# Gate matmuls over 128 rows, a new order of value chunks and of weight buffers in an eight-core decoder step

## The chip, the cores and the metric

The kernel runs on the 8 cores of one Trainium2 chip, one program on all of them. Every core computes 64 of the 512 prompt tokens (with six tokens ahead of them for the convolutions) and up to two sample tokens, 72 columns in all, and reads every weight itself; the cores exchange nothing. The metric is the device time of one execution, in microseconds, set by the slowest core.

## The reference

A two-layer decoder trunk with weights in fp32. Layer 0 has gated linear attention (GLA, 4 heads, gates through a matrix of rank 16) and retention (4 heads) behind one input and one output projection; layer 1 a short gated convolution; each is followed by a gated FFN with a convolution, and each of the four by a layer norm.

```python
z = x @ w_in
q_g, k_g, v_g, a_lr, r_g, q_r, k_r, v_r, g_r = split(z)
log_a = log_sigmoid(a_lr @ w_gate_up + b_gate) / GLA_TAU
o_g, s_gla = chunked_gated_linear_attention(q_g * GLA_DK ** -0.5, k_g, v_g, log_a, s_gla)
o_r, s_ret = chunked_gated_linear_attention(rotary(q_r), rotary(k_r) * RET_DK ** -0.5, v_r, log_g, s_ret)
y = concatenate([rms(o_g) * silu(r_g), group_norm(o_r) * silu(g_r)]) @ w_out
x = layer_norm(ALPHA * x + y)
x = layer_norm(ALPHA * x + conv_ffn(x))
```

## The kernel before

Keys and values of the attention layer are needed for the whole prefix, so each core projects all 512 tokens (four chunks `c` of 128) for `k_g`, `v_g`, `k_r`, `v_r`, and the 72 window columns alone for the queries and gates; this is called the mix stage. Two halves of `x`, tokens 0 to 255 (chunks 0 and 1) and 256 to 511, lie in `xp_lo` and `xp_hi`; window columns are in chunk 3. Behind it come the output projection, a normalisation, the FFN of layer 0, a normalisation, the short convolution, a normalisation, the second FFN and the last normalisation (`norm`, whose first instruction is L1473).

**Weights** come in 100 units of 1 MB (128 x 2048 fp32): 14 of the mix stage in the order `MIX` (L71), 4 of the output projection (14 to 17), then FFN, convolution, FFN. SP issues their loads in the order of their numbers (L541), each into a raw buffer; `wait_slot` (L513) holds it until the unit that had the buffer before is used up. There are 6 raw buffers in the mix stage and 9 from the FFN on; the three late ones lie on the memory of `xp_lo` and `xp_hi` (late buffer 6 on the first half of `xp_lo`, 7 on its second, 8 on the first half of `xp_hi`), and their first loads wait for all pieces (L519).

**Split.** Products are made in fp32r from high and low parts, three matmuls each (`products`, L618). ScalarE writes the high part (L994, five buffers, seven later), VectorE writes the rest in place over the raw data (L1208). Some units of the FFN's output (`PLAIN`) are used in fp32 as they are (L842).

**Order.** `mix_steps` (L223) writes out one list of steps, which TensorE, ScalarE and VectorE each walk through, doing their part: a piece (`pre` or `win`, one unit times one chunk or the window, 24 matmuls into one of three PSUM banks), the steps in between (`tree`, `state`, `turn_...`), and `split`, which says up to which unit parts are made. After the list the order of each engine is fixed in its own functions.

**Start.** TensorE runs 28 constant matmuls (L867), then low-rank pairs for the gates (L627) and piece 0, whose first half waits for `first_lo_made` and whose second for the rest of unit 0. **Gates**: during piece 3, `gates` (L674) and four `gate_pre` (L679) multiply `a_lr` by `up`, over 33 rows: 16 + 16 of the split rank and one of ones for the bias. `suffix` (L689, L690) sums gates over later tokens with 128 rows.

Of the kernel before, what the change touches and what calls it, by code (L numbers as in the profile page):

```python
# [27 lines left out]
P = 128  # L28
# [4 lines left out]
T = 512  # L33
# [8 lines left out]
NC = T // P  # L42
# [7 lines left out]
GH, GDK, DV, RH, RDK = 4, 64, 128, 4, 128  # L50
GG = GH * GDK // P
RANK = 16
# [9 lines left out]
RING, RING_LATE = 6, 9  # L62
HI, HI_LATE = 5, 7
AHEAD = 7
EARLY = 5
# [3 lines left out]

COLUMN = {"k_g": 256, "q_g": 0, "q_r": 1552, "k_r": 2064, "v_g": 512, "r_g": 1040, "g_r": 3088, "v_r": 2576}  # L70
MIX = [("k_g", 0), ("q_g", 0), ("q_r", 0), ("q_r", 1), ("v_g", 0), ("k_r", 0), ("v_g", 1), ("k_r", 1),  # L71
       ("r_g", 0), ("v_r", 0), ("r_g", 1), ("g_r", 0), ("g_r", 1), ("v_r", 1)]
A_LR = 1024
N_MIX = len(MIX)
N_MIXOUT = D // UC
# [6 lines left out]
U_FFN = [U_MIXOUT + N_MIXOUT, 0]  # L82
U_SC = U_FFN[0] + 3 * NQ
U_FFN[1] = U_SC + 4 * N_GROUPS
N_UNITS = U_FFN[1] + 3 * NQ
# [14 lines left out]
PLAIN = {ffn_out_units(l)[i] for l in range(DEPTH) for i in PLAIN_GROUPS}  # L100


def slots_of(few, many, again, units):

    first = sum(n < U_FFN[0] for n in units)
    old = [(first + i) % few for i in range(few)]
    late = old[:again] + list(range(few, many)) + old[again:]
    return {n: m % few if m < first else late[(m - first) % many] for m, n in enumerate(units)}


def unit_before(slots, n):

    return next((m for m in range(n - 1, -1, -1) if m in slots and slots[m] == slots[n]), None)
# [4 lines left out]
    return sum(slots[m] == slots[n] for m in slots if m <= n)  # L118


RAW_SLOT = slots_of(RING, RING_LATE, 2, list(range(N_UNITS)))
HI_SLOT = slots_of(HI, HI_LATE, HI, [n for n in range(N_UNITS) if n not in PLAIN])


def splits_up_to(n):
# [97 lines left out]
def mix_steps():  # L223

    def chunks(name):
        return [(name, j, c) for j in range(2) for c in range(NC)]

    order = [("k_g", 0, c) for c in range(NC)] + [("q_g", 0), ("q_r", 0), ("q_r", 1)]
    keys, values = chunks("k_r"), chunks("v_g")
    order += values[:2] + [p for pair in zip(values[2:], keys) for p in pair]  # L230
    order += [("r_g", 0), keys[-2], ("v_r", 0, 0), keys[-1], ("r_g", 1), ("v_r", 0, 1), ("g_r", 0), ("v_r", 0, 2), ("g_r", 1), ("v_r", 0, 3)]
    order += [("v_r", 1, c) for c in range(NC)]
    unit = {p: MIX.index(p[:2]) for p in order}
    end = {u: max(n for n, p in enumerate(order) if unit[p] == u) for u in range(N_MIX)}
    first = {u: min(n for n, p in enumerate(order) if unit[p] == u) for u in range(N_MIX)}
    after = {
        ("k_g", 0, 1): [("low_rank", 1), ("split", 3)],
        ("k_g", 0, 2): [("gates",), ("gates_pre",)],
        ("k_g", 0, 3): [("split", 4)],
        ("q_g", 0): [("split", 5), ("gates_ln",)],  # L240
        ("q_r", 1): [("gates_sum",), ("split", 6)],
        ("v_g", 0, 0): [("turn_kq",), ("split", 7), ("tree_diff",)],
        ("v_g", 0, 2): [("suffix",), ("prefix_keys",)],
        ("v_g", 0, 3): [("tree_exp",)],
        ("v_g", 1, 0): [("tree_mul", 0)],
        ("k_r", 0, 3): [("turn_ret", "q_r")],
        ("r_g", 1): [("turn_ret", "k_r")],
        ("v_r", 0, 1): [("turn_keys_g",), ("ret_scores",)],
        ("g_r", 0): [("gla_out",)],
        ("v_r", 0, 2): [("gla_norm",)],  # L250
        ("g_r", 1): [("gla_inc",)],
        ("v_r", 1, 0): [("turn_mix", 0)],
    }
    tree_at = order.index(("k_r", 0, 2))
    for n in range(2 * NC):
        after.setdefault(order[tree_at + n], []).insert(0, ("tree", n))
    states_from = {"v_g": order.index(("k_r", 0, 1)), "v_r": order.index(("r_g", 1))}
    steps = [("low_rank", 0), ("split", 2)]
    tail = []
    done = 7  # L260
    for n, p in enumerate(order):
        steps.append(("pre" if p[0][0] in "kv" else "win",) + p + (unit[p],))
        while tail and n >= states_from[tail[0][1]]:
            steps.append(tail.pop(0))
        if p[0][0] == "v":
            tail.append(("state",) + p)
        steps.extend(after.get(p, []))
        if n < len(order) - 1 and end[done - HI] < n and first.get(done, len(order)) - n <= EARLY:
            done += 1
            steps.append(("split", done))  # L270
    return steps + [("ret_begin", 0, 2)] + tail + [
        ("ret_begin", 2, RH), ("ret_out",), ("ret_norm",), ("split", U_FFN[0]), ("mix_out", 0), ("mix_out", 1), ("turn_mix", 1), ("mix_out", 2),
        ("split", U_FFN[0] + 1), ("mix_out", 3), ("ret_inc",)]


def build(nc, x_slots, x_rows, w_low, w_units, gate_up, vecs_in, tabs_in, masks_in, gla_in, ret_in, ln_rows, ret_rows, gla_row,
# [4 lines left out]
    def sem(name):  # L281
        if name not in made:
            made[name] = ctx.enter_context(nc.semaphore(name))
        return made[name]
# [5 lines left out]
    def sb(name, shape, dt=F32, offset=None):  # L290

        n = int(np.prod(shape[1:])) * (1 if dt == U8 else 4)
        o = at[0] if offset is None else offset
        if offset is None:
            at[0] += n + -n % 64
        assert at[0] <= base + room, (name, at[0] - base - room)
        return nc.alloc_sbuf_tensor_at(name, shape, dt, offset=o)
# [5 lines left out]
    with ctx:  # L303
# [14 lines left out]
        start = at[0]  # L318
# [11 lines left out]
        start = at[0]  # L330
        xp_raw = sb("xp_raw", [P, 2, KD, XHALF], F32, at[0])
        xp_lo, xp_hi = sb("xp_lo", [P, 2, KD, XHALF], F32R), sb("xp_hi", [P, 2, KD, XHALF], F32R)
        keys = at[0]
# [11 lines left out]
        mask_words = sb("mask_words", [P, LEVELS + 1, NT], F32, at[0])  # L345
        hm_hi, hm_lo = sb("hm_hi", [P, KD, NT], F32R), sb("hm_lo", [P, KD, NT], F32R)
        masks = sb("masks", [P, LEVELS + 1, NT], U8)
        up = sb("up", [2 * RANK + 1, GH * GDK])
        ones = sb("ones", [P, P])
        a_lr = sb("a_lr", [2 * RANK + 1, T])  # L350
        v_tok = sb("v_tok", [P, 3, 256])
        la_win, cum = sb("la_win", [P, GG, TP]), sb("cum", [P, GG, TP])
        gate_w = sb("gate_w", [P, GG, NT])
# [36 lines left out]
        ps = ctx.enter_context(nc.psum_tensor("ps", [P, 8, 512], F32))  # L390
# [29 lines left out]
        pieces = [s for s in STEPS if s[0] in ("win", "pre")]  # L420
        piece_no = {s: n for n, s in enumerate(pieces)}
        PROJ = 3
        STARTERS = 28
        piece_done = sem("piece_done")
# [35 lines left out]
                e.wait_ge(sem("last_made%d" % l), i + 1)  # L460


        used = [None] * N_UNITS
        for p, n in piece_no.items():
            used[p[-1]] = (piece_done, n + 1)
# [47 lines left out]
        def wait_slot(e, slots, n):  # L513

            before = unit_before(slots, n)
            if before is not None:
                e.wait_ge(*used[before])
            elif n >= U_FFN[0] and slots is RAW_SLOT:
                e.wait_ge(piece_done, len(pieces))  # L519
            elif n >= U_FFN[0]:  # L520
                e.wait_ge(sem("f_r_made"), NV)
                e.wait_ge(out_done, 2)

# [34 lines left out]
        @block.gpsimd  # L558
        def _(e):
            e.memset(a_lr[:, :], 1.0).then_inc(sem("a_cleared"), 1)  # L560
            e.dma_start(up[:, :], gate_up).then_inc(sem("up_loaded"), 16)
            e.memset(la_win[:, :, :], 0.0)
            e.memset(k_g[:, :, :], 0.0)
            e.memset(q_g[:, :, :], 0.0)
# [52 lines left out]
        def _(e):  # L617
# [6 lines left out]
            def low_pair(half, k):  # L624
# [4 lines left out]
                if half and k == KD - 1:  # L629
                    mm.then_inc(sem("low_summed"), 1)  # L630

            def piece(n, un, c0, n_rows):
                if n:
                    wait_split(e, un)
                if n >= PROJ:
                    e.wait_ge(piece_free[n % PROJ], n // PROJ)
                wh, wl = parts(un, KD)
                for k in range(KD):
                    if n in (0, 2) and k % XK == 0:
                        e.wait_ge(sem("x_split"), n + k // XK + 1)  # L640
                    if n == 0 and k % XK == 0:
                        if k == 0:
                            e.wait_ge(sem("low_split"), 1)
                        for kk in range(k, k + XK):
                            low_pair(0, kk)
                        if k == 0:
                            e.wait_ge(sem("first_lo_made"), 1)
                        else:
                            wait_split(e, un)
                    if n == 2 and k == XK:  # L650
                        for kk in range(XK, KD):
                            low_pair(1, kk)
                    if n == 2 and k < XK:
                        low_pair(1, k)
                    c = slice(c0 % XHALF, c0 % XHALF + n_rows)
                    mm = products(ps[0:n_rows, n % PROJ, 0:UC], xp_hi[:, c0 // XHALF, k, c], xp_lo[:, c0 // XHALF, k, c], wh[:, k, :], wl[:, k, :],
                                  k == 0, k == KD - 1)
                    if n == 3 and k == 0:
                        gates()
                    if n == 3 and 0 < k <= NC:  # L660
                        gate_pre(k - 1)
                mm.then_inc(piece_done, 1)
# [200 lines left out]
                    "turn_ret": turn_ret, "ret_scores": ret_scores, "turn_keys_g": turn_keys_g, "state": state, "gla_out": gla_out, "gla_inc": gla_inc,  # L863
                    "ret_begin": ret_begin, "ret_out": ret_out, "ret_inc": ret_inc, "turn_mix": turn_mix, "mix_out": mix_out}
            e.wait_ge(sem("ones_made"), 1)
            for i in range(STARTERS):
                e.matmul(ps[:, 7, 0:P], ones[:, :], ones[:, :], start=True, stop=True)  # L867
            for s in STEPS:
                if s[0] in todo:
                    todo[s[0]](*s[1:])  # L870
# [854 lines left out]
```

## Time and profile before

| | us |
|---|---|
| median of 3 runs | 438.4 (437.01 to 448.32) |
| the profiled execution | 440.14 |
| its span, slowest core (0) | 438.2 |
| its span, fastest core (6) | 432.2 |

PE is TensorE's matmuls, PEld its weight loads, DVE VectorE, ACT ScalarE, POOL GpSimd, SP the engine that issues loads. PEclk is the granted TensorE clock as a share of full speed. A matmul in fp32 is two records in the trace. Idle time of an engine that is not the bound costs nothing, and a stage is read by the engine or queue whose end the next stage waits for. Profile rows are of core 0 where no other core is named.

### The profile page before, as it was taken

The page shows a single profiled execution, that of the slowest core. Times are in us where ns is not written, and L with a number is a line of the kernel's source. Part 1 is how long each engine was busy: PE and PEld are TensorE (multiplying, and loading weights), DVE is VectorE, ACT ScalarE, POOL GpSimd, SP SyncE. Part 2 cuts the span into 40 slices and gives each one's busy share as a digit, 9 for nine tenths or more (in the row PEclk, how much of TensorE's full clock was granted, in tenths as well). Part 3 has the DMA queues.
Part 4 walks back from the last instruction along what each step waited for, and adds up shares of the span by engine and source line. Part 5 has one row for each costly group of instructions (what it writes and reads, how often), then busy time and mean ns, then how long its engine had stood idle before and what let it go on. Part 6 is the DMA issues. An engine that isn't in the chain of part 4 may idle for free.

```text
span 438.2 us, 6434 instructions; the slowest of 8 cores (432.2 to 438.2 us)
## 1 busy us (share of the span) xinstructions
PE 416.3 (95%) x2458; PEld 301.9 (69%) x2458; DVE 350.1 (80%) x642; ACT 264.7 (60%) x334; POOL 17.7 (4%) x35
## 2 busy tenths in 40 slices
PE   8899999999999999989999999999989999999993
PEld 8779999999999865656556554666755656556550
DVE  1545966687653689999998797989999999999965
ACT  2538532432435564798577767487745997687740
POOL 4000100000120000100000000000000000000000
PEclk9888999999999999999999999999999999999997
DMA  7996931330608999999999999999999999999600
GB/s 168 350 335 180 334 103 49 98 123 8 187 1 245 299 335 340 360 273 335 340 342 340 338 348 335 315 337 342 331 344 304 353 337 336 352 340 337 230 11 25
DMA packets 17712, 114.60 MB, mean 262 GB/s; under 512 B 2189, under 2 KB 2453, under 8 KB 5010
## 3 DMA queue, kind: packets, MB, share of 16 engines
q1 hardware_dynamic: 16306, 109.94, 76.2%
q0 software_dynamic: 1376, 4.26, 2.9%
q8 instruction: 19, 0.31, 0.3%
q14 instruction: 11, 0.09, 0.1%
HBM read 112.35 MB, written 1.84 MB: 261 GB/s over the span
## 4 chain that ended last, share of the span: by engine, by line
PE 53%; DVE 31%; DMA 11%; ACT 3%; issue 2%; SPq 0%; ACTq 0%; DVEq 0%
PE ps L620 14%; PE ps L622 13%; PE ps L621 13%; DVE w_lo L1208 12%; DMA w_raw<-w_units 7%; DVE late_lo L1208 6%; DMA late_raw<-w_units 4%; PE ps L842 4%; DVE x_tok L1486 1%; ACT w_hi L994 1%; DVE u L1522 1%; DVE xn L1482 1%; DVE u L1518 1%; PE ps L757 1%; PE ps L679 1%
## 5 line engine op out<-in xcount | busy, mean ns | idle before, releaser
L1208 DVE TENSOR_TENSOR w_lo<-w_raw,w_hi 128x2048 fp32r<-128x2048 f32 x57 | 129.0, 2285 | 25.7 <-ACT w_hi L994 25.7
L994 ACT ACTIVATE w_hi<-w_raw 128x2048 fp32r<-128x2048 f32 x57 | 108.4, 1914 | 22.2 <-DMA w_raw<-w_units 22.0
L620 PE MATMUL ps<-w_hi,xp_hi 128*128 128x256 f32 (+1 forms) x280 | 82.9, 296 | 1.7 <-DVE w_lo L1223 1.7
L621 PE MATMUL ps<-w_hi,xp_lo 128*128 128x256 f32 (+1 forms) x280 | 80.3, 287 | 0.0
L622 PE MATMUL ps<-w_lo,xp_hi 128*128 128x256 f32 (+1 forms) x280 | 80.3, 287 | 0.0
L620 PE MATMUL ps<-w_hi,x_hi 128*72 128x512 f32 (+1 forms) x140 | 54.7, 391 | 1.8 <-ACT u_tok L1139 1.1
L620 PEld LDWEIGHTS ps<-w_hi,xp_hi 128*128 128x128 f32 (+1 forms) x280 | 52.0, 186 | 5.3 <-issue 2.5
L622 PE MATMUL ps<-w_lo,x_hi 128*72 128x512 f32 (+1 forms) x148 | 55.6, 376 | 0.0
L621 PE MATMUL ps<-w_hi,x_lo 128*72 128x512 f32 (+1 forms) x140 | 53.2, 380 | 0.0
L621 PEld LDWEIGHTS ps<-w_hi,xp_lo 128*128 128x128 f32 (+1 forms) x280 | 52.2, 186 | 0.0
L622 PEld LDWEIGHTS ps<-w_lo,xp_hi 128*128 128x128 f32 (+1 forms) x280 | 52.1, 186 | 0.0
L1208 DVE TENSOR_TENSOR late_lo<-late_raw,w_hi 128x2048 fp32r<-128x2048 f32 x14 | 31.8, 2284 | 2.0 <-ACT w_hi L994 2.0
L994 ACT ACTIVATE w_hi<-late_raw 128x2048 fp32r<-128x2048 f32 x14 | 26.7, 1917 | 7.3 <-DMA late_raw<-w_units 7.3
L620 PEld LDWEIGHTS ps<-w_hi,x_hi 128*72 128x72 f32 x140 | 19.8, 141 | 14.4 <-issue 2.4
L1139 ACT ACTIVATE u_tok<-ps,tabs 72x512 f32<-72x512 f32 (+1 forms) x30 | 19.2, 648 | 15.6 <-PE ps L622 11.0
L620 PE MATMUL ps<-w_hi,h_hi 128*72 128x512 f32 x60 | 24.2, 403 | 4.6 <-DVE h_lo L1539 3.4
L620 PE MATMUL ps<-late_hi,x_hi 128*72 128x512 f32 (+1 forms) x76 | 28.5, 376 | 0.0
L622 PEld LDWEIGHTS ps<-w_lo,x_hi 128*72 128x72 f32 x148 | 20.9, 141 | 11.0
L1162 ACT ACTIVATE u<-ps,vecs 128x72 f32<-128x72 f32 x88 | 28.5, 403 | 0.0
L621 PE MATMUL ps<-late_hi,x_lo 128*72 128x512 f32 (+1 forms) x76 | 28.0, 369 | 0.0
L621 PEld LDWEIGHTS ps<-w_hi,x_lo 128*72 128x72 f32 x140 | 19.8, 141 | 11.2 <-issue 0.9
L622 PE MATMUL ps<-late_lo,x_hi 128*72 128x512 f32 (+1 forms) x68 | 25.9, 381 | 0.0
(254 smaller groups left out, 677.6 us busy)
## 6 DMA issues: line engine op xcount, KB each, us to landing
w_raw<-w_units SPq DMA_DIRECT2D x72, 1024.0 KB, 16.0
late_raw<-w_units SPq DMA_DIRECT2D x27, 1024.0 KB, 17.5
rows<-ln_rows POOLq DMA_DIRECT2D x8, 288.0 KB, 11.9
xp_raw<-x_slots SPq DMA_DIRECT2D x4, 512.0 KB, 10.7
w_raw<-w_units SPq DMA_DIRECT2D x2, 512.0 KB, 10.3
tabs<-tabs_in SPq DMA_DIRECT2D x1, 817.0 KB, 17.2
ret_new<-f_r POOLq DMA_DIRECT2D x1, 768.0 KB, 10.4
ss_r<-ret_in SPq DMA_DIRECT2D x1, 512.0 KB, 10.1
```

Of the source, the lines that this page charges most:

```text
L620: e.matmul(out, hi, wh, start=start, stop=False)
L621: e.matmul(out, lo, wh, start=False, stop=False)
L622: return e.matmul(out, hi, wl, start=False, stop=stop)
L679: mm = e.matmul(ps[:, 3 + c // 2, (c % 2) * 256:(c % 2) * 256 + 256], a_lr[:, c * P:(c + 1) * P], up[:, :], start=True, stop=True)
L757: mm = e.matmul(ps[:, 4, i * DV:(i + 1) * DV], kr_tok[:, c, i * RDK:(i + 1) * RDK], v, start=(c == 0 and i == 0), stop=(c == LAST), skip_g ...
L842: mm = e.matmul(ps[0:NT, ACCUM[i], :], h[:, kk + f, :], w[:, f, i * HALF:(i + 1) * HALF], start=kk + f == 0, stop=kk + f == NF - 1)
L994: e.activation(lead_of(n), raw(n), ACT.Copy).then_inc(hi_made, 1)
L1139: e.activation(u_tok[:, r % 4, 0:tiles * P], ps[0:NT, ROWS[r % 2], 0:tiles * P], ACT.Copy, scale=tab("is_token", NT)).then_inc(rows_copied, 1)
L1162: e.activation(u[:, i % 3, f, :], b[:, f, :], ACT.Identity, bias=vec("ffn_w%d" % l, 3 * NU + 4 * i + f), scale=vec("ffn_w%d" % l, 2 * NU + ...
L1208: e.tensor_tensor(low(n), raw(n), lead_of(n).bitcast(F32), ALU.subtract).then_inc(lo_made, 1)
L1482: link(e.scalar_tensor_tensor(xn[:, s], xn[:, s], ln_mean[:, 0:1], rows[:, 0, s], ALU.subtract, ALU.mult))
L1486: e.scalar_tensor_tensor(x_tok[:, s], xn[:, s], rstd[:, 0:1], rows[:, 1, s], ALU.mult, ALU.add).then_inc(sem("x_tok_made"), 1)
```

## The change

`up` and `a_lr` get 128 rows; `up` is cleared first (the rows of `a_lr` from 32 on are ones), so the gate matmuls run over 128 rows. Four constant matmuls are put between the low-rank pairs of piece 0 and its wait for the first weights. In `MIX`, `v_r` 1 changes place with `g_r` 1, and the pieces of `v_r` run in the order chunks 0 and 1 of both halves, then chunks 2 and 3. Raw and high-part buffers are handed out by written lists, and late buffers 6 and 8 wait only for the last piece that reads chunks 0 or 1 (`first_half_used`), 7 for all pieces.

The unit that each load waits for, worked out from both versions of the lists:

| unit | 14 | 15 | 16 | 17 | 18 | 19 | 20 | 21 | 22 | 23 |
|---|---|---|---|---|---|---|---|---|---|---|
| before | 8 | 9 | 10 | 11 | 12 | 13 | all pieces | all pieces | all pieces | 14 |
| after | 8 | 10 | 11 | 13 | first half | first half | 9 | 12 | all pieces | 14 |

From 23 on, both wait for the unit nine numbers earlier. Steps of `split` for units 14 to 17 stay among the last pieces; that of 17 moves there from behind `ret_norm`.

```diff
--- before.py
+++ after.py
@@ -69,7 +69,7 @@
 
 COLUMN = {"k_g": 256, "q_g": 0, "q_r": 1552, "k_r": 2064, "v_g": 512, "r_g": 1040, "g_r": 3088, "v_r": 2576}
 MIX = [("k_g", 0), ("q_g", 0), ("q_r", 0), ("q_r", 1), ("v_g", 0), ("k_r", 0), ("v_g", 1), ("k_r", 1),
-       ("r_g", 0), ("v_r", 0), ("r_g", 1), ("g_r", 0), ("g_r", 1), ("v_r", 1)]
+       ("r_g", 0), ("v_r", 0), ("r_g", 1), ("g_r", 0), ("v_r", 1), ("g_r", 1)]
 A_LR = 1024
 N_MIX = len(MIX)
 N_MIXOUT = D // UC
@@ -100,14 +100,6 @@
 PLAIN = {ffn_out_units(l)[i] for l in range(DEPTH) for i in PLAIN_GROUPS}
 
 
-def slots_of(few, many, again, units):
-
-    first = sum(n < U_FFN[0] for n in units)
-    old = [(first + i) % few for i in range(few)]
-    late = old[:again] + list(range(few, many)) + old[again:]
-    return {n: m % few if m < first else late[(m - first) % many] for m, n in enumerate(units)}
-
-
 def unit_before(slots, n):
 
     return next((m for m in range(n - 1, -1, -1) if m in slots and slots[m] == slots[n]), None)
@@ -118,8 +110,19 @@
     return sum(slots[m] == slots[n] for m in slots if m <= n)
 
 
-RAW_SLOT = slots_of(RING, RING_LATE, 2, list(range(N_UNITS)))
-HI_SLOT = slots_of(HI, HI_LATE, HI, [n for n in range(N_UNITS) if n not in PLAIN])
+RAW_ORDER = (4, 5, 1, 6, 8, 3, 0, 7, 2)
+RAW_LATE = MIX.index(("r_g", 1)) + RING - 1
+RAW_SLOT = {n: n % RING if n < RAW_LATE else RAW_ORDER[(n - RAW_LATE) % RING_LATE] for n in range(N_UNITS)}
+HI_FIRST, HI_ORDER = (0, 1, 3, 4, 2), (0, 1, 3, 4, 5, 6, 2)
+
+
+def hi_slot(m):
+
+    m -= N_MIX
+    return (m + N_MIX) % HI if m < 0 else HI_FIRST[m] if m < HI else HI_ORDER[(m - HI) % HI_LATE]
+
+
+HI_SLOT = {n: hi_slot(m) for m, n in enumerate(n for n in range(N_UNITS) if n not in PLAIN)}
 
 
 def splits_up_to(n):
@@ -228,8 +231,8 @@
     order = [("k_g", 0, c) for c in range(NC)] + [("q_g", 0), ("q_r", 0), ("q_r", 1)]
     keys, values = chunks("k_r"), chunks("v_g")
     order += values[:2] + [p for pair in zip(values[2:], keys) for p in pair]
-    order += [("r_g", 0), keys[-2], ("v_r", 0, 0), keys[-1], ("r_g", 1), ("v_r", 0, 1), ("g_r", 0), ("v_r", 0, 2), ("g_r", 1), ("v_r", 0, 3)]
-    order += [("v_r", 1, c) for c in range(NC)]
+    order += [("r_g", 0), keys[-2], ("v_r", 0, 0), keys[-1], ("r_g", 1), ("v_r", 0, 1), ("g_r", 0), ("v_r", 1, 0), ("g_r", 1), ("v_r", 1, 1)]
+    order += [("v_r", j, c) for j in range(2) for c in range(2, NC)]
     unit = {p: MIX.index(p[:2]) for p in order}
     end = {u: max(n for n, p in enumerate(order) if unit[p] == u) for u in range(N_MIX)}
     first = {u: min(n for n, p in enumerate(order) if unit[p] == u) for u in range(N_MIX)}
@@ -247,9 +250,9 @@
         ("r_g", 1): [("turn_ret", "k_r")],
         ("v_r", 0, 1): [("turn_keys_g",), ("ret_scores",)],
         ("g_r", 0): [("gla_out",)],
-        ("v_r", 0, 2): [("gla_norm",)],
+        ("v_r", 1, 0): [("gla_norm",)],
         ("g_r", 1): [("gla_inc",)],
-        ("v_r", 1, 0): [("turn_mix", 0)],
+        ("v_r", 0, 2): [("turn_mix", 0)],
     }
     tree_at = order.index(("k_r", 0, 2))
     for n in range(2 * NC):
@@ -265,7 +268,7 @@
         if p[0][0] == "v":
             tail.append(("state",) + p)
         steps.extend(after.get(p, []))
-        if n < len(order) - 1 and end[done - HI] < n and first.get(done, len(order)) - n <= EARLY:
+        if n < len(order) - 1 and end[unit_before(HI_SLOT, done)] < n and first.get(done, len(order)) - n <= EARLY:
             done += 1
             steps.append(("split", done))
     return steps + [("ret_begin", 0, 2)] + tail + [
@@ -345,9 +348,9 @@
         mask_words = sb("mask_words", [P, LEVELS + 1, NT], F32, at[0])
         hm_hi, hm_lo = sb("hm_hi", [P, KD, NT], F32R), sb("hm_lo", [P, KD, NT], F32R)
         masks = sb("masks", [P, LEVELS + 1, NT], U8)
-        up = sb("up", [2 * RANK + 1, GH * GDK])
+        up = sb("up", [P, GH * GDK])
         ones = sb("ones", [P, P])
-        a_lr = sb("a_lr", [2 * RANK + 1, T])
+        a_lr = sb("a_lr", [P, T])
         v_tok = sb("v_tok", [P, 3, 256])
         la_win, cum = sb("la_win", [P, GG, TP]), sb("cum", [P, GG, TP])
         gate_w = sb("gate_w", [P, GG, NT])
@@ -460,6 +463,7 @@
                 e.wait_ge(sem("last_made%d" % l), i + 1)
 
 
+        first_half_used = 1 + max(n for p, n in piece_no.items() if p[1] == "v_r" and p[3] < NC // 2)
         used = [None] * N_UNITS
         for p, n in piece_no.items():
             used[p[-1]] = (piece_done, n + 1)
@@ -515,9 +519,9 @@
             before = unit_before(slots, n)
             if before is not None:
                 e.wait_ge(*used[before])
-            elif n >= U_FFN[0] and slots is RAW_SLOT:
-                e.wait_ge(piece_done, len(pieces))
-            elif n >= U_FFN[0]:
+            elif slots is RAW_SLOT and slots[n] >= RING:
+                e.wait_ge(piece_done, len(pieces) if slots[n] == RING + 1 else first_half_used)
+            elif slots is HI_SLOT and n >= U_FFN[0]:
                 e.wait_ge(sem("f_r_made"), NV)
                 e.wait_ge(out_done, 2)
 
@@ -558,7 +562,9 @@
         @block.gpsimd
         def _(e):
             e.memset(a_lr[:, :], 1.0).then_inc(sem("a_cleared"), 1)
-            e.dma_start(up[:, :], gate_up).then_inc(sem("up_loaded"), 16)
+            e.memset(up[:, :], 0.0).then_inc(sem("up_cleared"), 1)
+            e.wait_ge(sem("up_cleared"), 1)
+            e.dma_start(up[0:2 * RANK + 1, :], gate_up).then_inc(sem("up_loaded"), 16)
             e.memset(la_win[:, :, :], 0.0)
             e.memset(k_g[:, :, :], 0.0)
             e.memset(q_g[:, :, :], 0.0)
@@ -629,6 +635,11 @@
                 if half and k == KD - 1:
                     mm.then_inc(sem("low_summed"), 1)
 
+            def constant(times):
+
+                for i in range(times):
+                    e.matmul(ps[:, 7, 0:P], ones[:, :], ones[:, :], start=True, stop=True)
+
             def piece(n, un, c0, n_rows):
                 if n:
                     wait_split(e, un)
@@ -644,6 +655,7 @@
                         for kk in range(k, k + XK):
                             low_pair(0, kk)
                         if k == 0:
+                            constant(4)
                             e.wait_ge(sem("first_lo_made"), 1)
                         else:
                             wait_split(e, un)
@@ -863,8 +875,7 @@
                     "turn_ret": turn_ret, "ret_scores": ret_scores, "turn_keys_g": turn_keys_g, "state": state, "gla_out": gla_out, "gla_inc": gla_inc,
                     "ret_begin": ret_begin, "ret_out": ret_out, "ret_inc": ret_inc, "turn_mix": turn_mix, "mix_out": mix_out}
             e.wait_ge(sem("ones_made"), 1)
-            for i in range(STARTERS):
-                e.matmul(ps[:, 7, 0:P], ones[:, :], ones[:, :], start=True, stop=True)
+            constant(STARTERS)
             for s in STEPS:
                 if s[0] in todo:
                     todo[s[0]](*s[1:])
```

## Rows read from the trace of the kernel before

**Rows 1.** The page, part 1: busy us by engine, share, instructions.

```profile
PE 416.3 (95%) x2458; PEld 301.9 (69%) x2458; DVE 350.1 (80%) x642; ACT 264.7 (60%) x334; POOL 17.7 (4%) x35
```

**Rows 2.** The list of cores: span and mean granted TensorE clock.

```profile
core 0: 438.2 us, clock 0.982
...
core 1: 435.7 us, clock 0.988
...
core 6: 432.2 us, clock 0.994
```

**Rows 3.** Table by stretches, core 0: engines' busy us, PEclk, DMA share, GB/s.

```profile
14.00:16.00 2.00, 2.00 (x11) 1.92 (x11) 1.95 (x2) 1.55 (x2) 0.00 (x0) 0.50 1.09 375
...
28.00:30.00 2.00, 2.00 (x11) 1.16 (x9) 1.78 (x2) 0.00 (x0) 0.00 (x0) 0.99 0.98 336
...
30.00:32.00 2.00, 2.00 (x6) 1.18 (x5) 0.00 (x0) 0.00 (x0) 0.00 (x0) 0.50 1.00 354
```

**Rows 4.** Timeline of TensorE, core 0, gates and suffix: start us, us.

```profile
26.47 0.66 PE L674 MATMUL ps<-a_lr,up 33*128 33x72 f32 x4
...
27.61 0.70 PE L679 MATMUL ps<-up,a_lr 33*128 33x256 f32 x2
...
28.23 0.39 PE L620 MATMUL ps<-w_hi,xp_hi 128*128 128x256 f32 x1
...
53.30 0.60 PE L689 MATMUL ps<-la_pre,tabs 128*128 128x256 f32 x2
```

**Rows 5.** Table by stretches, core 0, as above: the stages.

```profile
50.00:132.00 82.00, 81.56 (x731) 77.42 (x731) 57.16 (x155) 27.97 (x35) 5.46 (x6) 1.00 0.31 97
...
165.00:205.00 40.00, 37.53 (x178) 22.89 (x177) 39.15 (x64) 31.41 (x43) 1.59 (x3) 1.00 0.99 327
...
205.00:265.00 60.00, 58.27 (x254) 33.75 (x253) 53.07 (x106) 43.26 (x64) 0.56 (x1) 1.00 1.00 341
```

**Rows 6.** Timeline of VectorE, three normalisations: core 0, then core 1.

```profile
161.12 0.68 DVE L1473 SCALAR_TENSOR_TENSOR xn<-x_tok,ps 72x512 f32<-72x512 f32 x1 [0.93 <-PE ps L622]
...
268.44 0.68 DVE L1473 SCALAR_TENSOR_TENSOR xn<-x_tok,ps 72x512 f32<-72x512 f32 x1 [0.22 <-PE ps L842]
...
325.65 0.68 DVE L1473 SCALAR_TENSOR_TENSOR xn<-x_tok,ps 72x512 f32<-72x512 f32 x1
...
161.26 0.68 DVE L1473 SCALAR_TENSOR_TENSOR xn<-x_tok,ps 72x512 f32<-72x512 f32 x1 [0.92 <-PE ps L622]
...
267.05 0.68 DVE L1473 SCALAR_TENSOR_TENSOR xn<-x_tok,ps 72x512 f32<-72x512 f32 x1 [0.92 <-PE ps L842]
...
323.21 0.68 DVE L1473 SCALAR_TENSOR_TENSOR xn<-x_tok,ps 72x512 f32<-72x512 f32 x1
```

**Rows 7.** Timeline of TensorE, core 6: the gates and the suffix sums.

```profile
24.62 0.66 PE L674 MATMUL ps<-a_lr,up 33*128 33x72 f32 x4
...
48.95 0.60 PE L689 MATMUL ps<-la_pre,tabs 128*128 128x256 f32 x2
...
49.38 0.59 PE L690 MATMUL ps<-gate_t,ones 128*128 128x256 f32 x2
```

**Rows 8.** Timelines at the start: core 0 (PE, DVE), last row core 6.

```profile
1.09 8.87 PE L867 MATMUL ps<-ones 128*128 128x128 f32 x56 [1.09 <-DVE ones L1211]
...
13.09 0.58 PE L620 MATMUL ps<-w_hi,xp_hi 128*128 128x256 f32 x1 [1.74 <-DVE w_lo L1223]
...
15.25 1.23 DVE L1223 TENSOR_TENSOR w_lo<-w_raw,w_hi 128x1024 fp32r<-128x1024 f32 x1
...
16.98 0.28 PE L620 MATMUL ps<-w_hi,xp_hi 128*128 128x256 f32 x1
...
12.48 0.39 PE L620 MATMUL ps<-w_hi,xp_hi 128*128 128x256 f32 x1 [0.24 <-DVE w_lo L1223]
```

**Rows 9.** Timeline of SP's queue, core 0, from 131 to 135 us.

```profile
132.30 2.87 SPq L541 DMA_DIRECT2D w_raw<-w_units  x4
```

**Rows 10.** Timeline of TensorE, core 0, third unit of output projection.

```profile
156.65 0.45 PE L620 MATMUL ps<-w_hi,hm_hi 128*72 128x512 f32 x1 [1.04 <-DVE hm_lo L1434]
```

## The prediction

> **What bounds the kernel now.** I read the page first. TensorE is busy 95% of the span and VectorE 80% [rows 1], and over the FFN and short convolution the DMA queues look full as well, so the question is which of the three sets the end, and where. The list of cores tells most: spans go from 432.2 to 438.2 us, in the order of the granted clock, core 0 with 0.982 and core 6 with 0.994 [rows 2]. At half speed, time lost is the low share of the span: (1 - 0.982) x 438.2 = 7.9 us on core 0, (1 - 0.994) x 432.2 = 2.6 us on core 6, where it is the tail. The difference, 5.3 us, is nearly all of the 6.0 us between the spans. So what the clock loses early is not made up later.
>
> The table by stretches shows where core 0 loses it: at 14 to 16 us, and again from 30 us on, each at 0.50, that is at 1.2 instead of 2.4 GHz [rows 3]. Ahead of the second fall TensorE was not idle: 2.00 of 2.00 us busy from 28 to 30. What it did there is the gates (L674, L679), matmuls over 33 rows [rows 4]. The suffix sums later are fp32 matmuls as well, over 128 rows [rows 4].
>
> Then the stages. From 50 to 132 us TensorE is busy 81.56 of 82.00 us and the DMA queues 0.31; from 165 to 205 us VectorE is busy 39.15 of 40; from 205 to 265 us TensorE 58.27 of 60, with the queues at 1.00 [rows 5]. Full queues are not the bound by themselves: from the first normalisation to the second, core 1 takes 267.05 - 161.26 = 105.79 us, and six further cores take 105.8 as well; only core 0 takes 107.32, 1.53 more. From second to third core 0 takes 57.21, core 1 56.16 [rows 6]. Durations so alike on seven cores are those of engines in a fixed order, not of transfers.
>
> **The change, part by part.**
>
> *Gates over 128 rows.* The padded rows multiply ones by zeros; the number of matmuls stays. Two effects. First the clock. From the first gate matmul to the first suffix sum core 0 needs 53.30 - 26.47 = 26.83 us, core 6, whose clock did not fall there, 48.95 - 24.62 = 24.33 us [rows 4, 7]. If matmuls over 128 rows keep the clock as the suffix sums do, core 0 wins 2.50 us. If the rows do not matter, nothing. I take 2.5, because the suffix sums are the nearest rows: same type, same 256 columns, 128 rows. Second, the step itself: one such gate matmul (two records) takes 28.23 - 27.61 = 0.62 us [rows 4], one of the suffix sums 49.38 - 48.95 = 0.43 us [rows 7], both at full clock; the 33-row one waits for its weights. Four of them: 4 x 0.19 = 0.76 us on every core, between 0 and 0.8; I take 0.7.
> The Trainium skill (TensorE: Matmul & The Clock Gate, "Part 1: The HAM clock gate") says that the gate follows how busy the engine has been and that idle time brings it to half rate. By that rule alone, a stretch in which the trace has it busy throughout would not have fallen, and 128 rows would bring nothing there; that is the second rival, 435.6. The trace shows the fall behind a busy stretch.
> Clearing `up` costs GpSimd one memset and delays the load by it. All 35 instructions of GpSimd together are busy 17.7 us [rows 1] and the gates start at 24.62 at the earliest [rows 7]: nothing, unless some 15 us were added.
>
> *Four constant matmuls ahead of the first weights.* One costs 8.87 / 28 = 0.317 us (56 records are 28 matmuls), four 1.27 us. On core 0 TensorE waits 1.74 us there for VectorE's first low part [rows 8], so they are hidden; on core 6 it waits 0.24 us [rows 8], so they come 1.03 us late. They are to keep the clock through the first half of the first piece, which ran at 0.50 on core 0 [rows 3]. The gain is small: the second half cannot start before VectorE has made its low part, at 15.25 + 1.23 = 16.48 us, and it started at 16.98 [rows 8]. So at most 0.5 us on core 0, 0 at least; I take 0.45, and a loss of 1.03 on a core like 6, which has room (its span is 6.0 us shorter).
>
> *Order of the value chunks.* The same eight pieces, states and steps; chunks 0 and 1 of both halves come first, and `v_r` 1 is loaded before `g_r` 1. No instruction is added on TensorE; `turn_mix` 0 keeps its place. What it does: the first half of `xp_lo` and `xp_hi` is done four pieces before the last one ends, and two of the late buffers lie on it.
>
> *Buffers.* Unit 15 waited for unit 9 (`v_r` 0); now for 10, unit 16 for 11, 17 for 13, 18 and 19 for the first half. So 15 and 16 are issued right after `r_g` 1 and `g_r` 0, in the idle time before 132.30, where the kernel before issues four loads in a row [rows 9], and 17 to 19 before the pieces end. SP's queue is in order: unit 20 now waits for unit 9, whose last chunk comes later than before, but 21 and 22 behind it wait for the last piece anyway, and from unit 23 on every buffer has the same predecessor as before. What does the lead buy? On TensorE or VectorE nothing by itself, as the stages above are theirs; on core 0 it removes the excess of 1.53 and 57.21 - 56.16 = 1.05 us, 2.6 together. Between 0 and 2.6; on the slowest core otherwise 0.
> ScalarE and VectorE split unit 17 among the last pieces instead of between `ret_norm` and `hm_lo`. VectorE has 82.00 - 57.16 us free from 50 to 132 [rows 5], so the split is hidden there; if it were not, it would hold the rotated keys or scores up by one split. At `mix_out` 2 TensorE waits 1.04 us for `hm_lo` [rows 10]; a split is no longer ahead of it, and I take 0.25, between 0 and 1.04. What is late next is the transposed head itself. The high-part order changes no wait from unit 19 on.
>
> **The sum.** Core 0: 2.5 + 0.45 + 0.7 + 2.6 + 0.25 = 6.5, from 438.2 to 431.7. But the time is that of the slowest core, and others lose less: core 1 (435.7) lost (1 - 0.988) x 435.7 - 2.6 = 2.6 us to the clock; its first fall may stay, since the constants stand ahead of the first half alone, so 1.3 + 0.7 + 0.25 = 2.25, to 433.4. I take 433.2 for the slowest, 5.0 less than 438.2. The profiled execution took 440.14, 1.94 more than its span; the median of the runs is 438.4, so the forecast there is **433.4 us**.
>
> **Rivals.**
> 1. *As summed*, 433.4 (431.5 to 435.5). Chance 0.66.
> 2. *The row count does nothing*: the clock falls behind the gates as before, and loads are no cheaper. Left are 0.45 + 2.6 + 0.25 on core 0 (434.9) and 0.25 on core 1 (435.4): 2.8 less, 435.6. For it: TensorE was busy ahead of the fall [rows 3]. Against: no fall follows the 128-row sums, the clock stays at 1.00 from 50 us on [rows 4, 5]. Chance 0.16.
> 3. *The transfers are the bound after all*, as full queues from 205 to 265 us [rows 5] suggest. Then two units moved into idle time count in full on every core: 1.05 MB at 341 GB/s [rows 5] is 3.1 us each, 6.2 us, so core 1 would end at 427.2 and the time be 427.4. Against: 105.79 us on seven cores alike [rows 6]. Chance 0.10.
> 4. *Slower: the constants get in the way.* They stand on TensorE between the low-rank pairs and the first piece; price 1.27 us less the wait there. It decides where the first low part comes under 1.27 us after the pairs, and only if nothing else is won: then 438.4 + 1.03 = 439.4. For it: 0.24 us on core 6 [rows 8]. Against: the slow cores are those that waited. Chance 0.08.
>
> Beyond 2% (about what a measurement of this kernel can tell from no change; 8.8 us here) lie only rival 3 and what no row shows: faster 0.09, same 0.89, slower 0.02. The range leaves out rival 3 and the outer part of 4: 430.0 to 437.5.
>
> **What would show it.** Right: clock 1.00 from 28 to 37 us on every core; a gate matmul at about 0.43 us; 24 us from gates to suffix sums on the slowest core; loads of units 15 to 19 issued before 132 us; 105.8 and 56.2 us between normalisations on core 0 too; VectorE still full from 165 to 205. Wrong: the clock at 0.50 behind the gates (rival 2); under 105 us from the first to the second normalisation (rival 3); a first piece that starts a microsecond after its low part (rival 4); TensorE idle at the first half's end, followed by a new fall of the clock.

## The result, and the profile after

The changed kernel takes **434.25 us**, the median of nine runs (432.82 to 444.50), against 438.4 us before: the ratio is 0.9908, with a 95% interval of 0.9889 to 0.9926. It is faster by 0.9%; that is clear of the noise, but less than the 2% from which a change of this kernel counts as faster. The forecast was 433.4, from 430.0 to 437.5. (Ratios here and below leave out executions in which one die ran at a lower clock from end to end.) The profiled execution took 433.64 us, and its slowest core had a span of 431.9; before, these were 440.14 and 438.2.

The page of after, busy time by engine on its slowest core, and the list of its cores:

```profile
PE 412.0 (95%) x2466; PEld 300.5 (70%) x2466; DVE 350.2 (81%) x642; ACT 263.0 (61%) x334; POOL 18.0 (4%) x36
```

```profile
core 0: 430.6 us, clock 0.993
core 1: 430.0 us, clock 0.997
core 2: 431.9 us, clock 0.993
...
core 4: 431.8 us, clock 0.992
...
core 6: 431.7 us, clock 0.993
core 7: 429.4 us, clock 0.996
```

Beside [rows 1], TensorE has eight more records, the four constants, and is busy 4.3 us less; the other engines are within 2 us of before. Beside [rows 2], the spread between cores has shrunk from 6.0 to 2.5 us, and core 0 has gone from 0.982 to 0.993.

The table by stretches of core 0, columns as in [rows 3, 5]:

```profile
28.00:30.00 2.00, 2.00 (x17) 1.97 (x16) 0.49 (x2) 1.49 (x4) 0.00 (x0) 1.00 0.99 352
30.00:32.00 2.00, 2.00 (x19) 2.00 (x18) 0.83 (x2) 1.97 (x3) 0.00 (x0) 1.00 0.95 338
50.00:132.00 82.00, 81.56 (x742) 77.74 (x741) 54.04 (x151) 30.58 (x37) 5.47 (x6) 1.00 0.40 138
165.00:205.00 40.00, 37.37 (x174) 22.96 (x172) 39.79 (x70) 33.14 (x43) 1.59 (x3) 1.00 0.95 302
205.00:265.00 60.00, 59.74 (x249) 33.45 (x250) 53.42 (x102) 43.44 (x66) 0.56 (x1) 1.00 0.99 342
```

From 28 to 37 us the clock is 1.00 on all eight cores; on core 0 it was 0.50 from 30 us on [rows 3]. The queues now work in the quiet time before 132 us, 0.40 against 0.31 [rows 5], and the stages behind it are full as before: VectorE 39.79 of 40 us, then TensorE 59.74 of 60.

The timeline of TensorE on core 0, from the gates to the suffix sums:

```profile
24.63 0.56 PE L686 MATMUL ps<-a_lr,up 128*128 128x72 f32 x4
...
25.43 0.60 PE L691 MATMUL ps<-up,a_lr 128*128 128x256 f32 x2
25.68 0.47 PE L626 MATMUL ps<-w_hi,xp_hi 128*128 128x256 f32 x1
...
47.35 0.60 PE L701 MATMUL ps<-la_pre,tabs 128*128 128x256 f32 x2
```

From gates to suffix it is 47.35 - 24.63 = 22.72 us, and 22.70 to 22.72 on every core. That is 4.1 us less than core 0 took before (26.83), but also 1.6 less than core 6 (24.33), whose clock had not fallen [rows 4, 7]. From a gate matmul to the next product is 0.25 us; it was 0.62.

VectorE's three normalisations on core 0, SP's queue on core 0, and TensorE's third unit of the output projection on core 0:

```profile
155.00 0.68 DVE L1484 SCALAR_TENSOR_TENSOR xn<-x_tok,ps 72x512 f32<-72x512 f32 x1 [0.76 <-PE ps L628]
...
260.77 0.68 DVE L1484 SCALAR_TENSOR_TENSOR xn<-x_tok,ps 72x512 f32<-72x512 f32 x1 [0.90 <-PE ps L854]
...
317.56 0.68 DVE L1484 SCALAR_TENSOR_TENSOR xn<-x_tok,ps 72x512 f32<-72x512 f32 x1 [0.63 <-PE ps L628]
```

```profile
102.30 19.40 SPq L545 DMA_DIRECT2D w_raw<-w_units  x5
126.34 0.83 SPq L545 DMA_DIRECT2D late_raw<-w_units  x2
```

```profile
150.51 0.46 PE L626 MATMUL ps<-w_hi,hm_hi 128*72 128x512 f32 x1 [0.84 <-DVE hm_lo L1445]
```

First to second normalisation is now 105.77 us on core 0 too (107.32 in [rows 6]) and 105.74 to 105.79 on all eight. The burst of four loads at 132.30 [rows 9] is gone: the two rows hold the loads of units 13 to 19, and the four of the burst, units 15 to 18, go out from 105.18 to 126.34. The wait for `hm_lo` is 0.84 instead of 1.04 us [rows 10].

Two things keep the slowest core where it is. On cores 2 and 4 TensorE falls to 1.2 GHz in the first piece, behind a wait for the second half of x (1.81 and 1.89 us); and on cores 0, 3, 5 and 6 it falls at the end of the short convolution, where only cores 2 and 4 did before. At that place all eight cores now wait 2.14 to 2.15 us for `h_lo`; before, five of them waited only 1.20 to 1.91. The timeline of TensorE on core 2, the table of core 2, and the timeline of core 0 at the end of the convolution:

```profile
10.55 1.05 PE L641 MATMUL ps<-ones 128*128 128x128 f32 x8
...
14.85 0.30 PE L633 MATMUL ps<-xp_hi,low_parts 128*32 128x256 f32 x1 [1.81 <-DVE xp_lo L1228]
```

```profile
15.00:20.00 5.00, 4.86 (x29) 4.51 (x27) 3.48 (x3) 2.11 (x2) 0.00 (x0) 0.66 1.05 305
```

```profile
309.63 0.45 PE L626 MATMUL ps<-w_hi,h_hi 128*72 128x512 f32 x1 [0.70 <-DVE h_lo L1550]
309.92 0.40 PE L627 MATMUL ps<-w_hi,h_lo 128*72 128x512 f32 x1
...
314.78 0.53 PE L626 MATMUL ps<-w_hi,h_hi 128*72 128x512 f32 x1 [2.15 <-DVE h_lo L1550]
315.11 0.63 PE L627 MATMUL ps<-w_hi,h_lo 128*72 128x512 f32 x1
```

A product at 315.11 takes 0.63 us, where the same one at 309.92, at full clock, takes 0.40. From the second to the fourth normalisation a core of after with that fall needs 160.65 to 160.73 us, one without 159.46 to 159.51: the fall costs 1.2 us.

### The profile page after: what moved, and what is told of

Its sections match the earlier page's. It is cut to its first block, busy times and chain, and to the rows that moved or that the text cites. A ratio compares the mean times of both kernels' runs of the same rounds, so it can differ in the third digit from the quotient of the medians.

```text
span 431.9 us, 6451 instructions; the slowest of 8 cores (429.4 to 431.9 us)
## 1 busy us (share of the span) xinstructions
PE 412.0 (95%) x2466; PEld 300.5 (70%) x2466; DVE 350.2 (81%) x642; ACT 263.0 (61%) x334; POOL 18.0 (4%) x36
## 4 chain that ended last, share of the span: by engine, by line
PE 58%; DVE 34%; issue 3%; ACT 2%; DMA 2%; SPq 0%; ACTq 0%; DVEq 0%
PE ps L626 15%; PE ps L627 14%; PE ps L628 14%; DVE w_lo L1219 14%; PE ps L854 6%; DVE late_lo L1219 6%; DMA xp_raw<-x_slots 2%; DVE u L1533 2%; DVE u L1529 1%; DVE x_tok L1497 1%; DVE xn L1493 1%; DVE ln_stats L1485 1%; DVE xn L1484 1%; ACT w_hi L1005 1%; PE ps L769 1%
## 5 line engine op out<-in xcount | busy, mean ns | idle before, releaser
L1219 DVE TENSOR_TENSOR w_lo<-w_raw,w_hi 128x2048 fp32r<-128x2048 f32 x52 | 117.8, 2286 | 21.5 <-ACT w_hi L1005 21.4
L1005 ACT ACTIVATE w_hi<-w_raw 128x2048 fp32r<-128x2048 f32 x52 | 98.3, 1913 | 5.4 <-DMA w_raw<-w_units 5.4
L628 PE MATMUL ps<-w_lo,x_hi 128*72 128x512 f32 (+1 forms) x140 | 51.5, 368 | 0.0
L1219 DVE TENSOR_TENSOR late_lo<-late_raw,w_hi 128x2048 fp32r<-128x2048 f32 x19 | 43.1, 2284 | 1.3 <-ACT w_hi L1005 1.3
L1005 ACT ACTIVATE w_hi<-late_raw 128x2048 fp32r<-128x2048 f32 x19 | 36.0, 1914 | 0.9 <-DMA late_raw<-w_units 0.7
L1219 DVE TENSOR_TENSOR w_lo<-w_raw,late_hi 128x2048 fp32r<-128x2048 f32 x13 | 29.4, 2284 | 1.1 <-ACT late_hi L1005 1.1
L628 PE MATMUL ps<-late_lo,x_hi 128*72 128x512 f32 x76 | 29.9, 394 | 0.0
L1005 ACT ACTIVATE late_hi<-w_raw 128x2048 fp32r<-128x2048 f32 x13 | 24.7, 1917 | 5.4 <-DVE f_r L1439 3.7
```

The source lines that it names most:

```text
L628: return e.matmul(out, hi, wl, start=False, stop=stop)
L1005: e.activation(lead_of(n), raw(n), ACT.Copy).then_inc(hi_made, 1)
L1219: e.tensor_tensor(low(n), raw(n), lead_of(n).bitcast(F32), ALU.subtract).then_inc(lo_made, 1)
```

## The experiments

**The order alone, and everything but the order.** `e1_order_only` is the kernel before with the new order of `MIX`, of the value chunks and of the buffers. `e2_no_order` is the kernel before with the 128 rows and the four constants:

```diff
-        up = sb("up", [2 * RANK + 1, GH * GDK])
+        up = sb("up", [P, GH * GDK])
-        a_lr = sb("a_lr", [2 * RANK + 1, T])
+        a_lr = sb("a_lr", [P, T])
...
                         if k == 0:
+                            constant(4)
                             e.wait_ge(sem("first_lo_made"), 1)
```

> The kernel before with the new order of value chunks and the new buffer lists alone; gates over 33 rows, no constants. Theory 1 (the order moves transfers, which are no bound; it is worth the 0.2 us between retention output and first normalisation and the stall of a core that happens to wait for weights): ratio to the kernel before 0.997 to 1.000, 437 to 438.4 us; the clock at 0.50 behind the gates as before; 105.8 us from first to second normalisation. Theory 2 (the earlier transfers carry the gain): ratio 0.991 to 0.994, 434 to 436 us, with the clock falls of the kernel before.

> The kernel before with 128-row gates and the four constants; order of chunks and buffers as before. Theory 1: nearly the whole gain, ratio 0.991 to 0.993, 434.3 to 435.5 us, all loads of units 15 to 18 issued in a row as before, and 12.36 us from retention output to first normalisation instead of 12.17. Theory 2: ratio 0.996 to 0.999, 436.5 to 438 us.

Measured: e1 at 0.9985 of the kernel before (0.9959 to 1.001), e2 at 0.9896 (0.9853 to 0.994). The gates and constants are the whole gain; the order alone is worth nothing that can be measured. What it does can still be seen. With the new order, first to second normalisation took 105.73 to 105.81 us on each of the 96 cores of twelve profiled runs, after among them. With the old one, 14 of 16 cores took that, core 0 of before 107.32 [rows 6] and core 5 of e2 106.14, which then took 59.06 instead of 56.1 us to the third. The same shows from the second to the third: of the cores without a fall of the clock between the second and the fourth, five of eight took 56.6 to 57.2 us with the old order, one of 62 with the new (56.6; the others 56.1 to 56.2). By these counts the order takes away a stall that strikes one core or another.

**The constants.** `e3_no_const` is after without them:

```diff
-                            constant(4)
                             e.wait_ge(sem("first_lo_made"), 1)
```

> The changed kernel without the four constant matmuls. Theory 1: the gain of the constants is at most 0.5 us on a core whose clock falls ahead of piece 0, so ratio 0.990 to 0.993 (434 to 435.3 us); more cores than the two of the changed kernel (2 and 4) with the clock at 0.50 between 12 and 20 us. Rival (constants in the way): ratio 0.988 to 0.990, as cores that waited little before piece 0 start it a microsecond earlier.

Measured: 0.9878 (0.984 to 0.9916). Two cores fall in the first piece, at 13.25 and 16.82 us, as two do with the constants, where more were expected. Neither a gain nor a cost of them can be measured in the time. What they do shows in the count over all profiled runs: in or behind the wait for the first weights, four of the 32 cores without them fell (at 12.88 to 14.42 us: two of before, one of e1, one of e3), and none of the 80 with them.

**The rows.** `e4_rows33` is after with `up` and `a_lr` back at 33 rows, and so without the clearing of `up`; `e8`, `e11` and `e12` have 64, 96 and 48 in both tiles, the added rows of `up` being zero (here 48):

```diff
-        up = sb("up", [P, GH * GDK])
+        up = sb("up", [48, GH * GDK])
-        a_lr = sb("a_lr", [P, T])
+        a_lr = sb("a_lr", [48, T])
```

> The changed kernel with gates over 33 rows again (constants, order and buffers as changed). Theory 1 (rows hold the clock and let the gate step run closer): the clock at 0.50 for 3.4 to 6.8 us behind the gates on most cores, 24.3 to 26.8 us from the first gate matmul to the first suffix sum instead of 22.7, ratio 0.997 to 1.000, 437 to 438.4 us. Theory 3 (rows shorten the step alone, the clock falls had another cause): 24.3 us on every core, ratio 0.994 to 0.996, 435.8 to 436.7 us.

> The kernel after with the gates over 64 rows instead of 128 (up and a_lr of 64 rows, 31 of them zero in up). Theory 1 (any row count short of 128 makes the products behind a gate matmul wait for their weights, and lets the clock fall): the step from the second gate matmul to the fifth takes about 5.3 us as with 33 rows, and on some cores the clock falls behind it. Theory 2 (it is 33, a count that is not a multiple of 32, that is dear): the step takes 3.76 us as with 128 rows and no core falls. In between (about 4.5 us): the cost goes with the rows.

> The kernel after with the gates over 48 rows. The step takes 5.37 us by every theory. Theory 1 (the clock's fall behind the gates goes with the number of rows): between 33 rows (16 of 24 cores) and 64 rows (none of 8), so falls on 0 to 5 cores. Theory 2 (it is the odd count, 33, or any count that is not 32, 64, 96 or 128): falls on about 5 of 8 cores. Theory 3 (the 64-row run was chance): about 5 of 8 as well.

> The kernel after with the gates over 96 rows. With 64 rows the step took 5.37 us as with 33, but no core fell behind it. Theory 1 (the step is short only where the row count is that of the products around it, 128): 5.37 us, no fall. Theory 2 (from some count between 64 and 128 the weights are fetched ahead): 3.76 us. No fall on any core by both; a fall would say that the eight cores of the 64-row run were chance.

The 33 rows cost nearly the whole gain: e4 is at 0.9964 (0.9937 to 0.9992). Its clock falls behind the gates on six cores. The others, timed once each in their profiled execution, took 435.06 (48 rows), 435.51 (64) and 434.08 us (96). "Step" is from the first gate matmul of the window to the end of the last `gate_pre` (the median of the cores at full clock):

| rows | kernels, cores | falls behind the gates | step at full clock | gates to suffix |
|---|---|---|---|---|
| 33 | before, e1, e4: 24 | 16 | 5.37 us | 24.3 to 27.0 us |
| 48 | e12: 8 | 0 | 5.37 us | 24.3 us |
| 64 | e8: 8 | 0 | 5.37 us | 24.3 us |
| 96 | e11: 8 | 0 | 3.75 us | 22.7 us |
| 128 | after, e2, e3, e5, e6, e7, e9, e10: 64 | 0 | 3.75 us | 22.7 us (one core 23.3) |

So these are two effects, with two borders. The clock falls with 33 rows, and no longer with 48. The step is short from 96 rows on, and still long with 64; there neither theory held whole, as the step stayed long and yet no core fell. The table from 28 to 36 us shows the first effect: core 5 of `e4` with 33 rows, then core 0 of `e12` with 48.

```profile
28.00:36.00 8.00, 8.00 (x33) 6.21 (x32) 2.69 (x4) 3.94 (x6) 0.00 (x0) 0.63 0.66 238
```

```profile
28.00:36.00 8.00, 8.00 (x61) 7.07 (x60) 2.42 (x4) 5.78 (x8) 0.00 (x0) 1.00 1.00 331
```

TensorE is busy 8.00 of 8.00 us in both, at 0.63 in the one and 1.00 in the other. What it is about 33 rows that lowers the clock, these runs don't tell. The second effect stands in the timeline of the weight loads (core 0; first 48 rows, then 96):

```profile
25.83 0.29 PEld L691 LDWEIGHTS ps<-up,a_lr 48*128 48x128 f32 x2
26.45 0.19 PEld L626 LDWEIGHTS ps<-w_hi,xp_hi 128*128 128x128 f32 x1 [0.33 <-issue]
```

```profile
25.80 0.31 PEld L691 LDWEIGHTS ps<-up,a_lr 96*128 96x128 f32 x2
26.13 0.19 PEld L626 LDWEIGHTS ps<-w_hi,xp_hi 128*128 128x128 f32 x1
```

The load for the gate takes the same, 0.29 and 0.31 us. Behind 48 rows the load for the next product stands still for 0.33 us; behind 96 it follows at once. The Trainium skill (TensorEngine Tiling (Array Packing), "Tiling Modes") splits the array's rows into one tile of 128, two of 64 or four of 32, and says under "Key Properties" that changing the mode drains the engine. The place of the border, between 64 and 96 rows, agrees with that rule; no run here shows the mode itself.

**The two falls that are left.** `e5_second_const` fills the wait in the first piece, `e6_sc_warm` those at the end of the short convolution, `e7_both_warm` does both:

```diff
+                    if n == 0 and k == XK:
+                        constant(4)
                     if n in (0, 2) and k % XK == 0:
                         e.wait_ge(sem("x_split"), n + k // XK + 1)
...
+                if j > N_GROUPS:
+                    keep_warm(1 if j == N_GROUPS + 1 else 4, ROWS[0])
                 if j >= SC_LAG:
```

> The kernel after, plus four constant matmuls ahead of the wait for the second half of x in the first piece, where TensorE stands idle for 1.81 us on core 2 and 1.89 us on core 4 and where only those two cores fall to 1.2 GHz at 15.5 to 15.9 us. Theory 1 (that idle stretch is what lowers the clock there, and those cores are the slowest for it): no fall between 10 and 20 us on any core; a core that waited there starts its gates about 1.3 us earlier (25.6 instead of 26.9); a core that did not wait starts up to 1.05 us later; the slowest span falls by about 0.5 to 1.0 us, as the cores with a fall in the short convolution (431.1 to 431.7) are next; ratio to the kernel before 0.987 to 0.990. Theory 2 (constants there only stand in the way): falls as before, every core about 1 us later, ratio 0.992 to 0.994.

> The kernel after, plus one keep_warm matmul ahead of the wait of the last but one unit of the short convolution's projection and four ahead of the last, where TensorE waits 0.70 and 2.15 us for h_lo on core 0. Theory 1 (the clock falls at 315 to 317 us behind those waits): no fall between 305 and 322 us on any core; from the second to the fourth normalisation 159.5 us on all cores instead of 159.5 to 160.7; the slowest span stays with the cores of the first fall (431.8), so the ratio to the kernel before is 0.989 to 0.991, no measurable gain alone. Theory 2 (the fall comes from elsewhere): falls remain on about four cores.

> The kernel after with both: four constants ahead of the second half of x in the first piece, and the five keep_warm matmuls ahead of the last two waits of the short convolution. If each fall costs about 1.2 us on its own core and no core has both, only taking both away shortens the slowest core: span 430.3 to 430.8, 1.1 to 1.6 less than after, ratio to the kernel before 0.985 to 0.988, with no fall of the clock on any core behind the starters. If the falls are not what separates the cores, the spans stay between 429.4 and 431.9 and the ratio at 0.990.

Measured: e5 0.9887 (0.987 to 0.9905), e6 0.9884 (0.9865 to 0.9902), e7 0.9869 (0.9851 to 0.9887); medians of 433.71, 433.56 and 432.91 us against 438.85. With the constants ahead of the second half, no core of e5 fell in the first piece. Core 4, which in after had waited 1.89 us and fallen, waited 0.88 there and kept its clock. Core 2, whose table from 15 to 20 us had 0.66 in after, shows 1.00, but in this execution it did not wait there at all, as its first product had started at 12.93 us instead of 11.36:

```profile
15.00:20.00 5.00, 5.00 (x44) 4.89 (x43) 2.94 (x3) 1.92 (x2) 0.00 (x0) 1.00 1.01 312
```

The slowest span of e5 stayed at 431.9, not below, as three of its cores fell in the short convolution. In e6 none did. Core 0's timeline of TensorE ahead of the last of these waits, and its table there:

```profile
313.57 1.89 PE L863 MATMUL ps<-tabs 128*72 128x256 f32 x8
315.88 0.46 PE L626 MATMUL ps<-w_hi,h_hi 128*72 128x512 f32 x1 [0.42 <-DVE h_lo L1552]
```

```profile
314.00:320.00 6.00, 5.58 (x25) 3.33 (x24) 5.79 (x12) 1.02 (x1) 0.42 (x1) 1.00 1.00 347
```

From the second to the fourth normalisation all eight cores of e6 took 159.44 to 159.51 us. Counted over all profiled runs, the eleven without these five matmuls fell there on 41 of 88 cores, the three with them on none of 24. In the first piece the count settles less: behind the wait for the second half of x 8 of 88 cores fell without the second constants, and none of 24 with them. No core of e7 fell ahead of its last 6 us, in which every core of every run does, and its slowest span is 431.3 us, above the 430.3 to 430.8 expected.

**Against the kernel after.** To compare in one set of runs, `e9_after_again` is after as it is, and `e10_both_no_first` is e7 without the change's own four constants:

```diff
                         if k == 0:
-                            constant(4)
                             e.wait_ge(sem("first_lo_made"), 1)
```

> The kernel after, unaltered, timed beside the next kernel and against the same runs of the kernel before. Ratio to the kernel before 0.989 to 0.991 (0.9908 when first timed). Falls of the clock at 13 to 17 us on about two cores and at 315 to 320 us on about half of them, none behind the gates; spans 429.4 to 432.

> The kernel with both added groups (constants ahead of the second half of x, keep_warm ahead of the last two waits of the short convolution), but without the four constants of the change ahead of the first weights. Theory 1 (the first constants neither cost nor win anything where TensorE waits there, and cost up to 1 us where it does not): slowest span 429.8 to 430.8, ratio 0.985 to 0.987, within 0.002 of the kernel with all three and 0.002 to 0.005 below the unaltered kernel after of the same call. Theory 2 (they are needed, since the first half of the first piece falls without them): falls at 13 us on cores with a wait there, as on core 0 without them (13.25 us), slowest span 431 to 432, no gain over the kernel after.

Measured: e9 0.9882 (0.9859 to 0.9904), e10 0.9875 (0.9839 to 0.9911). No core of e10 fell ahead of its last 6 us; its slowest span was 431.0, that of e9 431.7. The falls are gone, but the ratio is less by only 0.0007, well inside the intervals. That e7 or e10 beats after is not shown: the unaltered kernel after had 0.9908 when first timed and 0.9882 here, and none of e5, e6, e7 and e10 is as far from 0.9882 as that.

## Why the prediction was right, and where it was not

**What bounds it: right, but not the whole.** The time was lost early on. e2 without the new order has the whole gain; e1 with 33 rows has none that can be measured, and falls behind the gates on four cores. But it was not the clock alone. With 48 and 64 rows the clock holds as well, and their times, one execution each (435.06 and 435.51 us), lie between the median of e4 (437.63) and the one execution with 96 rows (434.08). The step itself is the other part.

**The clock behind the gates: right.** It stays at 1.00 on all cores. The suffix sums were a fitting nearest row, though 48 rows do as well. Before, the falls cost core 0 2.50 us, and up to 2.7 elsewhere. By the Trainium skill (TensorE: Matmul & The Clock Gate, "Part 1: The HAM clock gate") the gate follows how busy the engine has been. With 33 rows, at 28 to 36 us, the trace does not agree, 0.63 with 8.00 of 8.00 us busy, and the measurement decides. At the end of the convolution it agrees: with the waits filled no core fell.

**The step itself: mis-sized.** "Four of them: 4 x 0.19 = 0.76 us" became 0.7, and it measured 24.33 - 22.72 = **1.61 us** from gates to suffix, the step alone 5.37 against 3.75. A gate and its three products went from 1.18 to 0.79 us, 0.39 each instead of 0.19, and the window's gates, which the sum left out, from 1.14 to 0.80. The 0.43 us of the suffix sums were no bound: those sit among their own kind, and the gate between products needs 0.25. What was lost with 33 rows lay mostly behind the gate and not in its own time: the weight load of the next product stood still for 0.33 us each time.

**The constants: right that they matter little.** They were put at 0.45 us on core 0 and a loss of 1.03 on a core like 6; neither is seen in the time. Four took 1.05 us, not 1.27, as the starters of [rows 8], from which that came, have slower ones among them (up to 582 ns a record on core 2 of after, where the median is 275).

**Order and buffers: right on the loads and the first to second normalisation.** Units 15 to 18, the burst at 132 us, and 19 behind them go out ahead of it, 105.8 us holds on core 0 too, and it is worth nothing that can be measured. The 56.2 us from second to third do not hold on core 0: it took 56.79, as its clock falls at 315 us, while the cores without that fall took 56.07 to 56.10. The split of unit 17 brought 0.2 us, with 0.25 forecast.

**The slowest core: right in kind, the time in part by luck.** "Its first fall may stay" holds for cores 2 and 4, and they are the slowest. A sign that the prediction named for being wrong, TensorE idle at the first half's end with a new fall behind it, shows on both. The falls at the end of the convolution, 1.2 us on cores 0, 3, 5 and 6, have no term in the sum. In the profiled executions the slowest span lost 438.2 - 431.9 = 6.3 us where 5.0 were forecast, and 0.9 of the difference is the mis-sized step. The median lost only 438.4 - 434.25 = 4.15 us: the execution from which the forecast took its 5.0 us (440.14) lay 1.7 us above the median before. The two errors work against each other, and that the time came within 0.9 us of the forecast owes something to that.

**The rivals.** The second, rows that do nothing, falls with e4 against e12 and e8. The third, transfers as the bound, falls with 105.74 to 105.79 us between normalisations, although loads start earlier. The fourth, constants in the way, falls with its own sign: in after the first product starts 0.05 to 0.07 us behind its low part on seven cores and 0.33 on core 5, not a microsecond. In other runs it was up to 1.71 us (core 6 of e6), on cores whose first low part was made earliest. e3 could not have told, as its interval holds the ratios with and without such a cost.

## What to carry to other kernels

Between matmuls over 128 rows, a small one over 33 to 64 rows cost the next one its early weight load: pad it with zeros, here to 96 rows or more, and read the gap behind it, not its own duration. A busy engine is no proof of a full clock; read the granted clock next to the busy time, core by core. And where the slowest of eight cores sets the time, a loss that strikes another core each time must be taken away on all of them before it shows.

## What the runs showed of the hardware that was not expected

The row count of these small matmuls has two separate borders, for the clock between 33 and 48 rows, for the weight load behind it between 64 and 96. A wait of 1.83 to 2.17 us in a stage otherwise busy was enough for TensorE to run at 1.2 GHz behind it, on about half of the cores (41 of 88). Of the 75 cores that waited 2.14 to 2.17 us there, 39 fell; of the 13 that waited 1.11 to 2.07, two did. One matmul ahead of the wait before it and four, worth 1.89 us, ahead of this one were enough to keep 2.4 GHz (0 of 24 fell).
